# The order of the first pass and its PSUM banks, and the last tile of a hybrid decoder step on Trainium2

## The chip, the cores and the metric

The kernel runs as one program on all 8 cores of one Trainium2 chip. Each core has TensorE (PE, matmuls), ScalarE (ACT), VectorE (DVE), GpSimd (POOL) and SyncE (SP, which here only issues DMAs). The cores work on their own parts of the batch and exchange nothing. The metric is the device time in microseconds (us) of the slowest core, less is better.

## The reference

One layer of a decoder trunk. Per core: one prompt of 2048 rows of width 1024 and 16 samples of 8 rows.

```python
xn = rmsnorm(x, norm_mix_w)
q_pre, f_pre, i_in, og, u_pre, v_pre, g_a, g_b = split(xn @ w_in)   # 4 x 512, 2 x 512, 2 x 1024
fg = lb + (1 - lb) * sigmoid(f_pre)                                 # forget gate, per head 128 keys
o_rec, s_new = hgrn2_recurrence(silu(q_pre), 1 - fg, i_in, log(fg), s_hgrn)   # chunks of 64 rows
o_a = rmsnorm(o_rec * sigmoid(og), hgrn_norm_w)
o_b = chunk_spatial_gate(gelu(u_pre), layernorm(gelu(v_pre)), w_spatial, b_spatial)  # chunks of 128
x = x + (sigmoid(g_a) * (o_a @ w_a_out) + sigmoid(g_b) * (o_b @ w_b_out)) @ w_o
x = x + conv_ffn(rmsnorm(x, norm_ffn_w), w_up, conv_w, conv_b, w_down)
x = x + sigmoid(rmsnorm(x, norm_ple_w) @ w_ple_gate) * (p @ w_ple_proj)
y = rmsnorm(x, final_w)
```

The recurrence needs, per chunk, keys divided and queries multiplied by the accumulated decay. That is what `scan`, `decay`, `e1`, `kt`, `keys`, `qt` and `query2` below work out.

## The kernel before

**Units and stages.** The 2048 prompt rows are four units of 512 rows (0 to 3), each of four tiles of 128 (i = 0 to 3). The 128 sample rows are a fifth unit, "s". Stage 1a, the first pass, goes through the units in the order 0, 1, "s", 2, 3: it normalises x, projects it, and does the recurrence and the spatial gate. Then come the merge (stage 1b, which begins with `gates` in the last lines of the first pass), the up-projection of the ConvFFN, its down-projection with the per-layer embedding, and a tail written out by hand for the last two tiles, HELD = (3, 2) and LAST = (3, 3).

**Order.** Each engine has its own list of calls, written out by hand for stage 1a: TensorE's from L698, ScalarE's from L1111, VectorE's from L1603, GpSimd's from L1999, SyncE's from L2357. An engine works its list off strictly in order. A call waits on semaphores for what it reads, and for the readers of what it overwrites. Nothing else orders the engines.

**Banks.** The 8 PSUM banks are handed out by `B.take` in the cyclic order given to `B.start(FIRST)`, to TensorE's calls in the order of the list. A take waits for the instruction that emptied the bank's last content. So a moved call changes its own bank and all later ones; `FIRST` and the order belong together.

**Calls of the first pass** (unit q, head or group h, tile i):

- `norm(u, k2)` (L427, L428): row sums of squares by matmul, from ScalarE's `sqx(u, k2)` (L887), which squares the loaded x. `rs(u)` (L897, L900) makes the reciprocal root, VectorE's `xn(u, k)` the eight parts of normalised x. `x_load(u)` (L2214, L2216) fetches the x of a unit into the single x buffer, once the eighth `xn` of the unit before it is done. The x of unit 0 comes in parts with the first loads.
- `fq(q, h, 0/1)` (L448) projects f and q of a head; ScalarE follows with `tf` (L926, a tanh), `tq` (L912), `ln(q, h)` (L941); VectorE with `scan`, `mid`; POOL with `decay(q, h)` (L1809 to L1815), `gab`; ScalarE with `gh` (L946) and `e1` (two exponentials, L957 and L961); VectorE with `kt`, `qt`; POOL with `keys(q, h)` (L1830) and `query2(q, h)` (L1841, L1844).
- `key_rows(q, h)` (L500) transposes the keys, `score(q, h)` (L486) multiplies queries by keys, `outer` (L511) adds to the state, `read_out` (L522, L526), `hnorm` (L536).
- `tok(q, i, "i"/"v")` (L460) projects i or v for a tile, 8 matmuls; ScalarE empties the bank with `vt` (L970) or `vg` (L1015, a Gelu). `chan(q, g, "og"/"u")` (L472) projects og or u; `tg`, `uu` (L1022). `spatial` (L553) is the causal mixing matrix. `s_heads` (L568) and `s_tok` (L576) are the projections of the sample unit.
- SyncE: `xn_store`, `ob_store` (L2227), `oa_store`, `rs_store` (L2235) write the first pass's results to HBM.
- ScalarE's functions are in different tables; a change of table is an ACT_TABLE_LOAD. `lb_tanh` and `lb_log` are two tiny calls on the forget gate's lower bound.

**Tail of LAST.** TensorE: `hT` transposes the normalised row halves (L850), `pg` (L863) is the gate's projection in three parts of 512, 256 and 256 columns (24 matmuls), `pp` (L872) the embedding's projection (4 matmuls). ScalarE: `tgate(u, i, n)` (L1219, tanh of each part), `held_sq(1)` (L1248), three squares with row sums (L1278), `y` (L1267 for HELD, L1282 for LAST). VectorE: per part the product `gp` (L1779) and the sum `hg` (L1782), three half-result products `hf` (L1785, L1790), the sum s7 (L1795). POOL: `held_hf(1)` (L2177), small sums h4, h5, s5, s6 (128x1), and two powers (L2195, L2204), the reciprocal roots. SyncE: the last two stores (L2521).

## Time and profile before

| | us |
|---|---|
| runs of the kernel before | 1071.39, 1067.52, 1067.38 (median 1067.52) |
| the profiled execution: its own time | 1062.13 |
| its span, first to last instruction of the slowest core (core 5) | 1060.6 |
| span of the shortest core (core 7) | 1055.3 |
| TensorE busy, core 5 | 1031.3 |
| idle time of TensorE from 0 to 40 us | 10.8 |
| idle time of TensorE from 40 to 260 us | 6.6 |
| start of `hnorm(3)`, near the end of the first pass, core 5 | 245.07 |
| start of the last activation, core 5 | 1054.96 |

The profiled execution is one execution. Its times and those of the runs are two different samples of the same kernel, so a difference worked out in the one is applied to the median of the other. All times of the profile are counted from the span's start. Matmuls are pipelined, and their ends are modelled.

### The profile page before, as it was taken

The numbers are of one execution on the slowest core, as the hardware profiler recorded it, in microseconds if no ns is written. First come the engines' busy times: TensorE is split into PE (matmuls) and PEld (weight loads), VectorE is DVE, ScalarE is ACT, GpSimd is POOL, SyncE is SP. The second block draws the span as 40 slices with busy tenths as digits, with TensorE's granted clock in tenths as the row PEclk, the third lists the DMA queues.
The fourth block names the chain that finished last, engine by engine and source line by source line (L and its number), as shares of the span: only waits on it lengthen the run. The fifth ranks groups of instructions, "written<-read, shape, count | busy, mean of one in ns | idle before, by whom it ended". The sixth has DMA issues, their size and how long they took to land.

```text
span 1060.6 us, 19613 instructions; the slowest of 8 cores (1055.3 to 1060.6 us)
## 1 busy us (share of the span) xinstructions
PE 1031.3 (97%) x5638; PEld 497.2 (47%) x5638; DVE 676.0 (64%) x1116; ACT 534.4 (50%) x1077; POOL 452.0 (43%) x637
## 2 busy tenths in 40 slices
PE   7899899999999999999999999999999999999995
PEld 3344554544444445544444445555444444444442
DVE  5678578975456555537788888899986433333334
ACT  4768689854233232224666665777764222222223
POOL 2526435764246423323543436655443233333332
PEclk9999999999999999999999999999999999999998
DMA  8951362657986568549991314921483557546331
GB/s 176 211 158 38 94 229 88 159 131 148 269 297 211 173 192 230 156 76 232 213 179 40 71 40 104 172 75 41 145 205 100 152 168 152 171 124 174 104 85 60
DMA packets 79064, 154.89 MB, mean 146 GB/s; under 512 B 40048, under 2 KB 46448, under 8 KB 75248
## 3 DMA queue, kind: packets, MB, share of 16 engines
q1 hardware_dynamic: 69312, 115.82, 34.8%
q0 software_dynamic: 9648, 37.82, 21.7%
q8 instruction: 49, 0.80, 0.3%
q14 instruction: 55, 0.45, 0.1%
HBM read 129.59 MB, written 51.10 MB: 170 GB/s over the span
## 4 chain that ended last, share of the span: by engine, by line
PE 86%; ACT 3%; DVE 3%; issue 3%; DMA 3%; POOL 2%; DVEq 0%; SPq 0%; POOLq 0%; ACTq 0%
PE bank L758 29%; PE bank L792 14%; PE bank L623 11%; PE bank L654 6%; PE bank L637 6%; PE bank L804 5%; PE bank L472 3%; PE bank L460 2%; PE bank L448 2%; PE bank L769 2%; DMA arena<-xpT 1%; PE bank L816 1%; DMA arena<-w_fq 1%; PE bank L839 1%; PE bank L683 0%
## 5 line engine op out<-in xcount | busy, mean ns | idle before, releaser
L758 PE MATMUL bank<-arena 128*128 128x512 bf16 x1408 | 307.6, 379 | 0.0
L1664 DVE SCALAR_TENSOR_TENSOR arena<-bank,arena 128x511 f32<-128x511 f32 (+1 forms) x352 | 242.5, 743 | 29.6 <-ACT arena L1166 27.1
L758 PEld LDWEIGHTS bank<-arena 128*128 128x128 bf16 x1408 | 136.9, 98 | 160.9
L2083 POOL TENSOR_TENSOR arena<-arena 128x512 bf16<-128x512 f32 x88 | 112.0, 1272 | 170.6 <-ACT arena L1171 159.8
L792 PE MATMUL bank<-arena 128*128 128x512 bf16 x704 | 154.4, 379 | 0.0
L1166 ACT ACTIVATE arena<-bank,arena 128x512 f32<-128x512 f32 x176 | 135.2, 777 | 0.1
L623 PE MATMUL bank<-arena 128*128 128x512 bf16 (+1 forms) x640 | 130.7, 347 | 0.0
L792 PEld LDWEIGHTS bank<-arena 128*128 128x128 bf16 x704 | 68.9, 98 | 83.1
L1078 ACT ACTIVATE arena<-bank 128x512 f32<-128x512 f32 (+1 forms) x80 | 41.7, 530 | 102.2 <-PE bank L623 102.2
L1962 POOL TENSOR_TENSOR arena<-arena 128x512 bf16<-128x512 f32 (+1 forms) x40 | 46.4, 1160 | 95.6 <-DVE arena L1559 90.1
L623 PEld LDWEIGHTS bank<-arena 128*128 128x128 bf16 x640 | 57.7, 98 | 61.1 <-issue 0.9
L637 PE MATMUL bank<-arena 128*128 128x512 bf16 (+1 forms) x320 | 71.9, 347 | 0.0
L1209 ACT ACTIVATE arena<-arena 128x1024 f32<-128x1024 f32 x17 | 18.0, 1059 | 106.5 <-DVE arena L1701 104.2
L1548 DVE SCALAR_TENSOR_TENSOR arena<-arena 128x512 f32<-128x512 f32 (+1 forms) x40 | 31.4, 786 | 59.0 <-ACT arena L1078 58.7
L1165 ACT ACTIVATE arena<-bank 128x2 f32<-128x2 f32 x176 | 30.2, 171 | 74.0 <-PE bank L758 73.9
L460 PE MATMUL bank<-arena 128*128 128x512 bf16 x256 | 61.9, 393 | 4.4 <-ACT arena L1015 2.5
L654 PE MATMUL bank<-arena 128*128 128x512 bf16 x272 | 60.9, 379 | 0.0
L804 PE MATMUL bank<-arena 128*128 128x512 bf16 x256 | 60.5, 379 | 0.0
L1171 ACT ACTIVATE arena<-arena 128x512 f32<-128x512 f32 x88 | 55.8, 634 | 6.5 <-DVE arena L1672 6.4
L472 PE MATMUL bank<-arena 128*128 128x512 bf16 x256 | 58.0, 379 | 0.7 <-DVE arena L1435 0.7
L448 PE MATMUL bank<-arena 128*128 128x512 bf16 x256 | 57.7, 379 | 1.0 <-DMA arena<-w_fq 1.0
L2141 POOL TENSOR_SCALAR arena<-arena 128x1 f32<-128x1 f32 x32 | 7.1, 222 | 120.8 <-ACT arena L1209 99.8
(250 smaller groups left out, 1413.3 us busy)
## 6 DMA issues: line engine op xcount, KB each, us to landing
arena<-w_up POOLq DMA_DIRECT2D x22, 512.0 KB, 11.3
d_g<-arena SPq DMA_DIRECT2D x20, 512.0 KB, 3.3
arena<-d_g SPq DMA_DIRECT2D x20, 512.0 KB, 5.8
arena<-w_in POOLq DMA_DIRECT2D x8, 1024.0 KB, 21.8
arena<-xp SPq DMA_DIRECT2D x16, 512.0 KB, 6.5
d_h<-arena SPq DMA_DIRECT2D x16, 512.0 KB, 5.1
arena<-d_h SPq DMA_DIRECT2D x16, 512.0 KB, 5.8
y_p<-arena SPq DMA_DIRECT2D x14, 512.0 KB, 3.7
```

Source lines behind the costliest of these rows:

```text
L448: m = e.matmul(p[:, :], wfq[h][:, a, k, :], x[:, k, :], start=k == 0, stop=k == 7)
L460: m = e.matmul(p[:, :], xv[q][:, k, col(i)], wt[:, k, :], start=k == 0, stop=k == 7)
L472: m = e.matmul(p[:, :], wt[:, k, col(h)], xv[q][:, k, :], start=k == 0, stop=k == 7)
L623: m = e.matmul(p[:, 0:n], wt[d // 4][:, k, col(d % 4)], xm[:, k, :], start=k == 0, stop=k == 7)
L637: m = e.matmul(p[:, 0:n], (wav if nm == "a" else wbv)[:, k, col(d)], src[:, k, :], start=k == 0, stop=k == 3)
L654: m = e.matmul(p[:, :], mv[:, d, col(i)], wov[:, d, col(hf, 512)], start=d == 0, stop=d == 7)
L758: m = e.matmul(p[:, :], wup[j][:, k, col(a)], x2v[q][:, k, :], start=k == 0, stop=k == 7)
L792: m = e.matmul(p[:, :], g[:, k, col(i)], vDn[:, k, col(hf, 512)], start=k == 0, stop=k == NJ - 1)
L804: m = e.matmul(p[:, :], RHT[u, i][:, col(k)], vPg[:, k, col(hf, 512)], start=k == 0, stop=k == 7)
L1166: e.activation(out=Y[q, j][:, col(a, 512)], in_=p[:, :], func=AF.Identity, scale=cwc(2, c), bias=cbc(c)).then_inc(*up("a3", "y0", q, j, a))
L1664: s = e.scalar_tensor_tensor(out=ya[:, n:512], in0=B.of("up", q, j, a)[:, 0:512 - n], scalar=cwc(k, c), in1=ya[:, n:512], op0=ALU.mult, op ...
L2083: e.tensor_tensor(out=g[:, col(j % 4, 512)], in0=y[:, 0:512], in1=y[:, 512:1024], op=ALU.mult).then_inc(*up("o3", "g", q, j))
```

## The change

All five call lists of the first pass hold the same calls before and after (220 of TensorE, 231 of ScalarE, 275 of VectorE, 133 of GpSimd, 47 of SyncE), in another order, and `FIRST` (228 takes, before and after) names other banks. One wait moves with them: the keys' last scaling `decayed(0, i)` waits for `gab(0, 3)` at its second call and not its first.

In the tail, TensorE does `pp` ahead of `pg`. ScalarE does `tgate(LAST, 0)` ahead of `held_sq(1)`, the squares in the order 1, 0, 2, `y(HELD, 0)` behind them, and issues the DMA of the last half itself. The sum `hg` of part 0 and the sum s7 move from VectorE to POOL; VectorE makes the halves in the order 1, 2, 0. On POOL two pairs of small sums become one instruction each.

```diff
--- before.py
+++ after.py
@@ -696,37 +696,37 @@
-        fq(0, 1, 1); fq(0, 2, 0); fq(0, 2, 1); fq(0, 3, 0); fq(0, 3, 1); tok(0, 0, "i"); key_rows(0, 0); score(0, 0)
-        tok(0, 1, "i"); key_rows(0, 1); score(0, 1); tok(0, 2, "i"); key_rows(0, 2); score(0, 2); tok(0, 3, "i")
...
-        norm("s", 0); norm("s", 1); fq(1, 1, 1); fq(1, 2, 0); fq(1, 2, 1); fq(1, 3, 0); fq(1, 3, 1); tok(1, 0, "i")
-        chan(1, 0, "og"); key_rows(1, 0); score(1, 0); norm("s", 2); norm("s", 3); hnorm(0); chan(1, 1, "og")
-        chan(1, 0, "u"); key_rows(1, 1); score(1, 1); chan(1, 1, "u"); chan(1, 2, "u"); key_rows(1, 2); score(1, 2)
-        chan(1, 2, "og"); tok(1, 1, "v"); tok(1, 2, "v"); tok(1, 3, "v"); s_heads("f", ("a1", "tf", "s", 0))
-        s_tok("i"); key_rows(1, 3); score(1, 3); tok(1, 1, "i"); outer(1, 0); tok(1, 2, "i"); tok(1, 3, "i")
-        outer(1, 1); outer(1, 2); norm(2, 0); norm(2, 1); outer(1, 3); spatial(1, 0)
...
+        fq(0, 1, 1); fq(0, 2, 0); fq(0, 2, 1); fq(0, 3, 0); fq(0, 3, 1); tok(0, 0, "i"); score(0, 0); tok(0, 1, "i")
+        key_rows(0, 0); key_rows(0, 1); tok(0, 2, "i"); score(0, 1); tok(0, 3, "i"); chan(0, 0, "og")
+        chan(0, 1, "og"); key_rows(0, 2); chan(0, 2, "og"); score(0, 2); key_rows(0, 3); chan(0, 3, "og")
...
+        fq(1, 1, 0); spatial(0, 3); tok(1, 0, "i"); norm("s", 0); norm("s", 1); chan(1, 0, "u"); chan(1, 1, "u")
+        norm("s", 2); hnorm(0); fq(1, 1, 1); fq(1, 2, 0); norm("s", 3); fq(1, 2, 1); fq(1, 3, 0); fq(1, 3, 1)
+        tok(1, 1, "i"); tok(1, 2, "i"); score(1, 0); tok(1, 3, "i"); key_rows(1, 0); chan(1, 2, "u"); score(1, 1)
+        tok(1, 1, "v"); key_rows(1, 1); tok(1, 2, "v"); score(1, 2); key_rows(1, 2); tok(1, 3, "v"); score(1, 3)
+        key_rows(1, 3); norm(2, 0); s_heads("f", ("a1", "tf", "s", 0)); outer(1, 0); chan(1, 0, "og"); outer(1, 1)
+        chan(1, 1, "og"); norm(2, 1); spatial(1, 0); spatial(1, 1); outer(1, 2); outer(1, 3)
...
@@ -852,6 +852,15 @@
             if hf == 0:
                 gate(*HELD, 1)
                 ple(*HELD, 1)
+        for hf in range(2):
+            p, old = B.take(("pp", u, i, hf), ("v4", "gp", u, i, 2 * hf))
...
+            for k in range(2):
+                m = e.matmul(p[:, :], RPT[u, i][:, col(k)], vPp[:, k, col(hf, 512)], start=k == 0, stop=k == 1)
+            m.then_inc(*up("p4", "pp", u, i, hf))
         for n, (lo, hi) in enumerate(((0, 512), (512, 768), (768, 1024))):
...
             m.then_inc(*up("p4", "pg", u, i, n))
-        for hf in range(2):
...
@@ -1108,29 +1108,29 @@
-        lb_tanh(); lb_log(); sqx(0, 0); sqx(0, 1); sqx(0, 2); sqx(0, 3); rs(0); tq(0, 0); tf(0, 0); tf(0, 1)
-        tq(0, 1); tf(0, 2); tq(0, 2); ln(0, 0); ln(0, 1); ln(0, 2); tq(0, 3); gh(0, 0); e1(0, 0); gh(0, 1); tf(0, 3)
...
-        vg(0, 3); tf(1, 0); sqx("s", 0); sqx("s", 1); tq(1, 0); vg(1, 0); ln(1, 0); sqx("s", 2); sqx("s", 3)
-        tf(1, 1); uu(0, 2); uu(0, 3); tf(1, 2); tq(1, 1); tq(1, 2); gh(1, 0); e1(1, 0); ln(1, 1); ln(1, 2); vt(1, 0)
-        tq(1, 3); gh(1, 1); tg(1, 0); e1(1, 1); gh(1, 2); tf(1, 3); e1(1, 2); tg(1, 1); rs("s"); ln(1, 3); rh(0)
-        uu(1, 0); uu(1, 1); gh(1, 3); e1(1, 3); vg(1, 1); vg(1, 2); sqx(2, 0); sqx(2, 1); vg(1, 3); vt(1, 1)
...
+        sqx(0, 0); lb_tanh(); sqx(0, 1); sqx(0, 2); sqx(0, 3); rs(0); tf(0, 0); ln(0, 0); lb_log(); tq(0, 0)
+        tf(0, 1); tq(0, 1); tf(0, 2); ln(0, 1); e1(0, 0); ln(0, 2); tf(0, 3); gh(0, 0); tq(0, 2); tq(0, 3); gh(0, 1)
...
+        sq(0, 1); vg(1, 0); sqx("s", 0); sqx("s", 1); ln(1, 0); uu(0, 2); uu(0, 3); sqx("s", 2); tf(1, 1); sq(0, 2)
+        sq(0, 3); uu(1, 0); uu(1, 1); e1(1, 0); sqx("s", 3); vt(1, 0); gh(1, 0); ln(1, 1); rh(0); rs("s"); tq(1, 1)
+        tf(1, 2); tq(1, 2); e1(1, 1); tf(1, 3); tq(1, 3); vt(1, 1); ln(1, 2); gh(1, 1); ln(1, 3); vt(1, 2); e1(1, 2)
+        gh(1, 2); e1(1, 3); vt(1, 3); gh(1, 3); vg(1, 1); sqx(2, 0); vg(1, 2); vg(1, 3); sqx(2, 1); tg(1, 0)
...
             *up("a4", "hT", 0))
         tgate(*HELD, 1)
+        cuts = ((0, 512), (512, 768), (768, 1024))
+        tgate(u, i, 0, *cuts[0])
         held_sq(1)
-        cuts = ((0, 512), (512, 768), (768, 1024))
-        for n, (lo, hi) in enumerate(cuts):
-            tgate(u, i, n, lo, hi)
-        e.wait_ge(*on("o4", "r2", *HELD))
-        e.wait_ge(*on("o4", "hf", *HELD, 0))
-        e.activation(out=RHF[HELD][:, 0:512], in_=RHF[HELD][:, 0:512], func=AF.Copy,
-                     scale=RST[HELD][:, 5:6]).then_inc(*up("a4", "y", *HELD, 0))
-        for n, (lo, hi) in enumerate(cuts):
-            e.wait_ge(*on("v4", "hg", u, i, n))
+        tgate(u, i, 1, *cuts[1])
+        tgate(u, i, 2, *cuts[2])
+        for n in (1, 0, 2):
+            lo, hi = cuts[n]
+            e.wait_ge(*on("v4" if n else "o4", "hg", u, i, n))
...
             e.activation(out=jk[:, lo:hi], in_=RTG[u, i, n][:, 0:hi - lo], func=AF.Square,
                          accum_out=RST[u, i][:, 2 + n:3 + n], scale=RD).then_inc(*up("a4", "ysq", u, i, n))
+        e.wait_ge(*on("o4", "r2", *HELD))
...
+        e.activation(out=RHF[HELD][:, 0:512], in_=RHF[HELD][:, 0:512], func=AF.Copy,
+                     scale=RST[HELD][:, 5:6]).then_inc(*up("a4", "y", *HELD, 0))
...
+        e.wait_ge(*on("a4", "y", u, i, 0))
+        e.dma_start(out=rows(y_p, y_s, u, i)[:, 0:512], in_=RHF[u, i][:, 0:512]).then_inc(*dma("st_z30", 0))
@@ -1600,34 +1604,34 @@
+        consts(); xb(0); xb(1); lb_diff(); lb_gates(); xb(2); xb(3); xb(4); xb(5); xb(6); xb(7); xn(0, 0); xn(0, 1)
+        xn(0, 2); raw_f(0); xn(0, 3); xn(0, 4); xn(0, 5); xn(0, 6); xn(0, 7); raw_f(1); raw_q(0); scan(0, 0)
+        raw_q(1); tq(0, 0); mid(0, 0); scan(0, 1); qt(0, 0); tq(0, 1); kt(0, 0); mid(0, 1); scan(0, 2); mid(0, 2)
+        kt(0, 1); kh(0, 0); qt(0, 1); tq(0, 2); kh(0, 1); kt(0, 2); sc(0, 0); scan(0, 3); tq(0, 3); qt(0, 2)
...
+        sp(0, 2); mid(1, 0); sp(0, 3); kt(1, 0); vn(1, 0); scan(1, 1); qt(1, 0); xn("s", 0); xn("s", 1); xn("s", 2)
+        xn("s", 3); xn("s", 4); mid(1, 1); xn("s", 5); xn("s", 6); tq(1, 1); xn("s", 7); kt(1, 1); tq(1, 2)
+        qt(1, 1); tq(1, 3); sc(1, 0); scan(1, 2); scan(1, 3); kh(1, 0); mid(1, 2); mid(1, 3); sc(1, 1); qt(1, 2)
...
@@ -1778,26 +1782,23 @@
-            e.wait_ge(*on("v4", "gp", u, i, n))
-            e.tensor_tensor(out=tg, in0=tg, in1=h[:, lo:hi], op=ALU.add).then_inc(*up("v4", "hg", u, i, n))
+            if n > 0:
+                e.wait_ge(*on("v4", "gp", u, i, n))
+                e.tensor_tensor(out=tg, in0=tg, in1=h[:, lo:hi], op=ALU.add).then_inc(*up("v4", "hg", u, i, n))
...
-        for n, (lo, hi) in enumerate(cuts):
-            e.wait_ge(*on("v4", "hg", u, i, n))
+        for n in (1, 2, 0):
+            lo, hi = cuts[n]
+            e.wait_ge(*on("v4" if n else "o4", "hg", u, i, n))
...
-        st = RST[u, i]
-        e.wait_ge(*on("a4", "ysq", u, i, 2))
-        e.wait_ge(*on("o4", "s6"))
-        e.tensor_scalar(out=st[:, 7:8], in0=st[:, 4:5], scalar1=st[:, 6:7], scalar2=None, op0=ALU.add).then_inc(
-            *up("v4", "s7"))
...
@@ -1852,7 +1853,7 @@
-            if i == 0:
+            if i == (1 if q == 0 else 0):
+        first_loads(); decay(0, 0); gab(0, 0); decay(0, 1); keys(0, 0); query2(0, 0); gab(0, 1); decay(0, 2)
+        keys(0, 1); query2(0, 1); gab(0, 2); keys(0, 2); decay(0, 3); keys(0, 3); gab(0, 3); decayed(0, 1)
...
+        ob(0, 1); decay(1, 0); ob(0, 2); ob(0, 3); ms(1, 0); keys(1, 0); gab(1, 0); decay(1, 1); query2(1, 0)
...
@@ -2181,26 +2182,28 @@
-        e.wait_ge(*on("a4", "ysq", *HELD, 0))
-        e.tensor_scalar(out=sh[:, 4:5], in0=sh[:, 2:3], scalar1=EPS, scalar2=None, op0=ALU.add).then_inc(
-            *up("o4", "h4"))
         e.wait_ge(*on("a4", "hsq", u, i))
         rstd4(u, i, 0, 1, 4.0 * EPS, "r1")
         held_hf(1)
+        e.wait_ge(*on("a4", "ysq", *HELD, 0))
         e.wait_ge(*on("a4", "ysq", *HELD, 1))
-        e.wait_ge(*on("o4", "h4"))
-        e.tensor_scalar(out=sh[:, 5:6], in0=sh[:, 3:4], scalar1=sh[:, 4:5], scalar2=None, op0=ALU.add).then_inc(
-            *up("o4", "h5"))
+        e.tensor_scalar(out=sh[:, 5:6], in0=sh[:, 2:3], scalar1=sh[:, 3:4], scalar2=epsc[:, 0:1], op0=ALU.add,
+                        op1=ALU.add).then_inc(*up("o4", "h5"))
...
+        tg = RTG[u, i, 0]
+        e.wait_ge(*on("v4", "gp", u, i, 0))
+        e.wait_ge(*on("v4", "h", u, i, 0))
+        e.tensor_tensor(out=tg, in0=tg, in1=RH[u, i][:, 0:512], op=ALU.add).then_inc(*up("o4", "hg", u, i, 0))
+        e.wait_ge(*on("a4", "ysq", u, i, 1))
         e.wait_ge(*on("a4", "ysq", u, i, 0))
-        e.tensor_scalar(out=st[:, 5:6], in0=st[:, 2:3], scalar1=EPS, scalar2=None, op0=ALU.add).then_inc(
-            *up("o4", "s5"))
-        e.wait_ge(*on("a4", "ysq", u, i, 1))
-        e.wait_ge(*on("o4", "s5"))
-        e.tensor_scalar(out=st[:, 6:7], in0=st[:, 3:4], scalar1=st[:, 5:6], scalar2=None, op0=ALU.add).then_inc(
-            *up("o4", "s6"))
-        e.wait_ge(*on("v4", "s7"))
+        e.tensor_scalar(out=st[:, 6:7], in0=st[:, 2:3], scalar1=st[:, 3:4], scalar2=epsc[:, 0:1], op0=ALU.add,
+                        op1=ALU.add).then_inc(*up("o4", "s6"))
+        e.wait_ge(*on("o4", "s6"))
+        e.wait_ge(*on("a4", "ysq", u, i, 2))
+        e.tensor_scalar(out=st[:, 7:8], in0=st[:, 4:5], scalar1=st[:, 6:7], scalar2=None, op0=ALU.add).then_inc(
+            *up("o4", "s7"))
+        e.wait_ge(*on("o4", "s7"))
         e.tensor_tensor(out=st[:, 7:8], in0=st[:, 7:8], in1=negh[:, 0:1], op=ALU.pow).then_inc(*up("o4", "r2", u, i))
@@ -2354,13 +2357,13 @@
    -        early_load(); ident_load(); x_load(1); consts_late(); xn_store(0); x_load("s"); xn_store(1); oa_store(0)
-        ob_store(0, 0); ob_store(0, 1); ob_store(0, 2); ob_store(0, 3); rs_store(0); x_load(2); xn_store("s")
-        ob_store(1, 0); ob_store(1, 1); consts_s(); ob_store(1, 2); consts_s2(); xn_store(2); ob_store(1, 3)
...
+        early_load(); ident_load(); x_load(1); consts_late(); xn_store(0); x_load("s"); xn_store(1); ob_store(0, 0)
+        ob_store(0, 1); ob_store(0, 2); x_load(2); ob_store(0, 3); oa_store(0); ob_store(1, 0); ob_store(1, 1)
+        rs_store(0); consts_s(); ob_store(1, 2); xn_store("s"); consts_s2(); x_load(3); s_stores(); ob_store(1, 3)
...
-            for hf in (1, 0):
+            for hf in (1, 0) if t == HELD else (1,):
                 e.wait_ge(*on("v4" if hf else "a4", "y", u, i, hf))
                 e.dma_start(out=y[:, col(hf, 512)], in_=RHF[t][:, col(hf, 512)]).then_inc(
```

## Rows read from the trace of the kernel before

**Rows 1.** The page's first section: busy us, share of the span, instructions

```profile
PE 1031.3 (97%) x5638; PEld 497.2 (47%) x5638; DVE 676.0 (64%) x1116; ACT 534.4 (50%) x1077; POOL 452.0 (43%) x637
```

**Rows 2.** Span and mean granted TensorE clock of each core

```profile
core 5: 1060.6 us, clock 0.992
...
core 7: 1055.3 us, clock 0.994
```

**Rows 3.** TensorE's waits, 0 to 260 us, core 5: sum, times, longest

```profile
PE bank L500 <- POOL arena L1830: 3.6, 2, 2.9
...
PE bank L500 <- POOL arena L1809: 1.0, 1, 1.0
```

**Rows 4.** Chain that ended last, core 5: start, us, what

```profile
245.07 0.86 PE bank L536 x4
...
1054.96 0.72 ACT arena L1282
```

**Rows 5.** The same chain, core 7

```profile
239.75 0.86 PE bank L536 x4
...
1049.63 0.72 ACT arena L1282
```

**Rows 6.** Timeline of TensorE, core 5: start, us, work, [idle before, releaser]

```profile
37.44 0.38 PE L500 MATMUL bank<-arena 128*128 128x128 bf16 x4 [2.93 <-POOL arena L1830]
...
44.04 1.89 PE L460 MATMUL bank<-arena 128*128 128x512 bf16 x8
...
119.41 5.30 PE L460 MATMUL bank<-arena 128*128 128x512 bf16 x16 [2.47 <-ACT arena L1015]
```

**Rows 7.** Timeline of ScalarE at the start, core 5

```profile
8.12 1.06 ACT L887 ACTIVATE arena<-arena 128x1024 bf16<-128x1024 f32 x1 [1.81 <-DMA arena<-xpT]
...
27.91 1.28 ACT L941 ACT_TABLE_LOAD   x1
29.21 2.23 ACT L941 ACTIVATE arena<-arena 128x512 f32<-128x512 f32 x3
...
34.25 0.72 ACT L961 ACTIVATE arena<-arena 128x512 f32<-128x512 f32 x1
```

**Rows 8.** Timeline of POOL at the start, core 5

```profile
35.07 0.76 POOL L1815 TENSOR_TENSOR arena<-arena 128x8 f32<-128x8 f32 x1
...
36.13 1.06 POOL L1830 TENSOR_TENSOR arena<-arena 128x256 bf16<-128x256 bf16 x1
...
39.08 1.06 POOL L1830 TENSOR_TENSOR arena<-arena 128x256 bf16<-128x256 bf16 x1
```

**Rows 9.** Timelines of SyncE and ScalarE, 100 to 120 us, core 5

```profile
104.32 0.33 SPq L2216 DMA_DIRECT2D arena<-xpT  x1
...
116.78 2.00 ACT L887 ACTIVATE arena<-arena 128x1024 bf16<-128x1024 f32 x2 [5.29 <-PE bank L460]
```

**Rows 10.** The same two places, core 7

```profile
103.95 0.33 SPq L2216 DMA_DIRECT2D arena<-xpT  x1
...
112.24 2.00 ACT L887 ACTIVATE arena<-arena 128x1024 bf16<-128x1024 f32 x2 [1.13 <-DMA arena<-xpT]
```

**Rows 11.** Window 120 to 140 us, core 5: engines' busy us, TensorE clock, DMA share, GB/s

```profile
120.00:140.00 20.00, 19.72 (x181) 12.37 (x180) 14.41 (x23) 15.26 (x25) 10.78 (x13) 0.92 0.16 50
```

**Rows 12.** Timelines of TensorE, ScalarE, VectorE and POOL in the tail, core 5

```profile
1044.93 3.63 PE L863 MATMUL bank<-arena 128*128 128x512 bf16 x24 [0.75 <-DVE arena L1771]
...
1047.12 1.15 ACT L1219 ACTIVATE arena<-bank,arena 128x512 f32<-128x512 f32 x2
...
1052.46 0.42 ACT L1278 ACTIVATE arena<-arena 128x256 bf16<-128x256 f32 x1 [0.35 <-DVE arena L1782]
...
1049.11 0.69 DVE L1779 SCALAR_TENSOR_TENSOR arena<-arena,bank 128x512 f32<-128x512 f32 x1 [2.77 <-PE bank L872]
...
1046.54 1.27 POOL L2177 TENSOR_TENSOR arena<-arena 128x512 f32<-128x512 f32 x1 [1.84 <-DVE arena L1752]
...
1054.25 0.56 POOL L2204 TENSOR_TENSOR arena<-arena 128x1 f32<-128x1 f32 x1 [0.88 <-DVE arena L1795]
```

185 lines of the change are left out of this document (85 added, 100 removed), and 12 rows, old and new, of the table FIRST.

## The prediction, made before the changed kernel had been run

> **What bounds the kernel now.** I read the page first: TensorE is busy 97% of the span, every other engine at most 64% [rows 1]. The change leaves TensorE's work the same, 220 calls of the first pass and the 28 matmuls of the last tile's two projections, so it can only win idle time of TensorE, stretches at a lower clock, and what comes behind the last matmul.
>
> The cores come next. They differ by 5.3 us, core 5 with 1060.6 the longest and core 7 with 1055.3 the shortest [rows 2], though they do the same. The chain that ended last says where that arises. On core 5 `hnorm(3)` (L536) starts at 245.07 and the last activation (L1282) at 1054.96 [rows 4], 809.89 apart; on core 7 it is 239.75 and 1049.63 [rows 5], 809.88 apart. So from the end of the first pass on the cores run alike to a hundredth, and the whole difference was made before 245. The kernel's time is the first pass of the slowest core, plus a stretch that this change touches only in its last 10 us, plus the end. TensorE stands still for 10.8 us in the first 40 (mostly for first loads, which stay) and for 6.6 us from there to 260.
>
> Then the waits of TensorE. Of the 6.6 us, two stand out: 2.47 us before the `tok` at 119.41, for ScalarE's `vg` (L1015) [rows 6], and 1.04 for POOL's `decay` (L1809), before `key_rows(1, 0)` at 94.22 [rows 3]. The timeline shows more beside the first: the 16 matmuls after it took 5.30 us, where 8 take 1.89 and start 1.73 after one another [rows 6], so 16 take 3.45 at full clock; 1.85 were lost at half clock, and the window 120 to 140 has a granted clock of 0.92 [rows 11]. Wait and clock cost core 5 together 4.3 us; core 7 has neither. That is most of the 5.3 between them.
>
> Why is `vg` late? ScalarE stood 5.29 us before its two `sqx(2, k)` at 116.78 [rows 9]. The row names TensorE as releaser, but on core 7 the same pair waits for the x load and starts at 112.24 [rows 10], and on both cores `x_load(2)` was issued at 104 [rows 9, 10]. So the load took 12.4 us to land on core 5 and 8.3 on core 7, and `vg(1, 3)`, which frees the bank that `tok(1, 2, "i")` takes, is queued behind the squares.
>
> **The change, part 1: the start, +1.0 (0 to +2.5).** TensorE waits 2.93 us at `key_rows(0, 0)`, started at 37.44, for `keys(0, 0)` on POOL [rows 6, 8]. That chain sets the start, and the new ScalarE list alters it. `sqx(0, 0)` now comes ahead of `lb_tanh`, which puts two table loads of 1.28 [rows 7] between it and `sqx(0, 1)`: `sqx(0, 1)` at 12.1 and not 9.6, `rs(0)` done at 17.5 and not 16.6. `fq` doesn't need that (the projections run on the x that isn't normalised yet). VectorE's raw f is ready at about 20.5, before and after. From there I sum the new list, with 1.28 for a load, 0.6 to 0.75 for an activation of 128x512 and 1.4 for `e1` (two exponentials) [rows 7]: load and `tf` 22.4, load and `ln(0, 0)` 24.4, then load and `tq` (its input comes at 25.1) 27.0, `tf`, `tq`, `tf` 28.8, load and `ln(0, 1)` 30.9, `e1(0, 0)` 32.3, `ln(0, 2)` 33.1, load and `tf(0, 3)` 35.0, `gh(0, 0)` 35.2. In all four loads and not three ahead of `gh(0, 0)`, but `ln(0, 0)` ran earlier. On POOL `decay(0, 1)`, 0.76 to 1.1 [rows 8], gets ahead of `keys(0, 0)`, which ends at 37.5 (before 37.2). `score(0, 0)` now is the first to wait, as long as `key_rows` did, and `keys(0, 1)` comes behind `query2`, `gab` and `decay(0, 2)`. In the trace the two `keys` start 2.95 apart [rows 8]; with a decay between them and `kt(0, 1)` later on VectorE I get 42.6 for its end. `key_rows(0, 1)`, now only two `tok` behind, waits for it: a second wait of 1.4 to 2.7 us. Since four short calls move behind, `tok(0, 3, "i")` starts at 44.8, before 44.04 [rows 6]. I take +1.0 at `outer(0, 0)`. The lower bound is 0 (the later waits of this chain, 0.7 of the 3.6 in [rows 3], are won back), the upper 2.5 (a second wait as long as the first, 2.93, less the 0.4 that the first calls gained).
>
> By a rule of the Trainium skill, ScalarE: Activation LUTs, section What ACT_TABLE_LOAD costs, each switch costs 1.28 us of load and about 1.38 of drain, 2.66 together. The row shows a load at 27.91 and the next activation at 29.21 [rows 7], 1.30 later, so no drain, and the measurement decides. By the page the one load more ahead of `gh(0, 0)` would make the start 1.4 worse, and the sum below -3.0 and not -4.4.
>
> **Part 2: what is removed, -5.3.** `key_rows(1, 0)` is moved behind three `fq` and three `tok`, 9 us of TensorE work, and its `decay` isn't, so the 1.04 go. The 2.47 and 1.85 go if the x of unit 2 is there in time. `x_load(2)` no longer stands behind `oa_store(0)`, `ob_store(0, 3)` and `rs_store(0)` in SyncE's list. It still waits for `xn("s", 7)`, and that comes earlier: 11 calls of VectorE are taken from ahead of it, and `rs("s")` loses two `e1`, five tanh and an `ln` from ahead of it (it gets `rh(0)` and two `uu`). I get `xn("s", 7)`, and the issue, at 99.4 (98 to 100) and not 104.32, so x lands at 107.7 to 111.8 by the two latencies above.
>
> **Part 3: what takes its place, +1.2 (0 to 3.9).** `norm(2, 0)` is wanted earlier too: two `chan` of og, three `outer`, `spatial` and others that stood ahead of it are now behind, 9.4 us of work, which puts it at about 112.5. Ahead of `sqx(2, 0)` ScalarE now has `e1(1, 2)`, `e1(1, 3)`, `vt`, `gh` and `vg(1, 1)`, which by the same prices end at 112.5, so `sqx(2, 0)` ends at 113.8. `keys(1, 3)`, behind `gh(1, 3)`, ends at 113.9, and `key_rows(1, 3)` is wanted at about 112. So the wait for a load becomes a wait for ScalarE or POOL, 0 to 2.0 us, the upper end 3.9 with a spell at half clock as in [rows 6]. I take 1.2, nearer to the bare wait: at half clock TensorE was found after a wait of 2.47 here, and the 1.04 at 94.22 left the next stretch at full clock.
>
> **Part 4: the rest of the pass, +0.8 (0 to 3).** `x_load(3)` goes at 135.5 and not at 141.93: no wait hung on it. The other waits of before, 3.1 us in pieces of at most 0.7, may go or stay. Against that, 220 calls got new banks. Tight are `s_heads("q")`, whose bank is `chan(1, 1, "og")`'s, ended 1.4 us before; GpSimd's weights for the merge, which wait for `fq(3, 3, 1)` with `keys(3, 0)` behind them; and `gates(0, 0)`, ahead of which ScalarE must have emptied a late `chan`. The upper bound is one more wait of the size of 2.93 [rows 6]. One more table load, 1.28, lies beside idle time of ScalarE, which is busy 50% [rows 1].
>
> First pass: +1.0 - 5.3 + 1.2 + 0.8 = -2.3.
>
> **Part 5: the tail, -2.0 (-1.0 to -2.4).** `pg` starts at 1044.93 after 0.75 us of idle time for VectorE's copy of the transposed half [rows 12]. `pp` needs nothing of that half, and its 4 matmuls, 4 x 0.216 = 0.86, fill that gap. So `pp` is there before `pg` ends and not 0.9 after. Part 0 of the gate is done at 1046.8, its tanh at 1047.4, now ahead of `held_sq(1)`; `gp` of part 0 starts at 1047.5, before 1049.11 [rows 12]. On POOL `held_hf(1)` runs until 1047.81, then h5 and its power to 1049.2, then the sum `hg` of part 0: 128x512, as `held_hf(1)`, 1.27 [rows 12], until 1050.5. Meanwhile VectorE makes `gp` and `hg` of part 1 by 1049.6 and of part 2 by 1050.5. The squares follow in the order 1, 0, 2, the last with its sum done at 1052.0; before, it started at 1052.46 and was done at 1053.0 [rows 12]. One small sum less stands between it and the power: s7 until 1052.35 and power until 1052.95, where the power ran from 1054.25 to 1054.81 [rows 12]. Before, s7 also stood behind three `hf` on VectorE. `y` then starts at 1053.1 and not 1054.96 [rows 4]: -1.86. The last store is issued by ScalarE right behind its `y` and no longer behind another issue of SyncE (0.33 each [rows 9]): about -0.2 more, rounded to -2.0. The lower gain, -1.0, is if POOL's `hg` is as late as 1051.5 and the squares wait for it; the higher one, -2.4, counts the issue in full and the small sums at 0.2.
>
> The Trainium skill, DMA: Bandwidth & Descriptors, section Issuing engines are not separate DMA queues, says that a DMA issued by another engine runs on the same 16 DMA engines and saves only issue time. No row here shows a DMA of ScalarE; by the page the gain is the one issue, and it changes no term.
>
> **The sum.** -2.3 - 2.0 = -4.3; with the working's decimals, -4.4. The profiled execution's own time, 1062.13 with a span of 1060.6 and 1.5 around it, becomes 1057.7. The runs' median lies 5.4 above that execution, which I take to stay: 1067.5 - 4.4 = 1063.1. About 0.5% (5.3 us) is what a measurement of this kernel can tell from no change.
>
> **The rivals.**
>
> - *All of it works, 1060.3 (chance 0.22).* The start costs nothing, no new wait arises: -5.3 - 2.0 = -7.3. For it: core 7, which has x 4 us earlier, is 5.3 shorter with the order of before. Against it: ScalarE's `e1(1, 3)` and POOL's `keys(1, 3)` end after they are wanted.
> - *The order only moves the waits, 1065.5 (0.18).* Start, `keys(1, 3)`, a half-clock spell and bank waits take back all 5.3; the tail is left, -2.0. This is also the case in which the new order does not do what it says. For it: new waits at their upper bounds, 2.5 + 3.9, would be more than what goes.
> - *x of unit 2 is late, 1069.1 (0.10), slower.* If `xn("s", 7)` is not earlier, `x_load(2)` is issued at 104.3 and lands at 116.7 as on core 5, while `norm(2, 0)` is wanted at 112.5 and not at 121. The first square ends at 117.8: a wait of 5.3 and 1.85 at half clock, 7.15 where 4.3 was. Sum: +1.0 - 1.0 + 2.8 + 0.8 - 2.0 = +1.6. It decides from an issue later than 102 with core 5's latency. Against it: what was taken from ahead of `xn("s", 7)`.
> - *The forecast, 1063.1 (0.50)*, own range 1061 to 1065.
>
> **How the numbers follow.** The range holds the first three cases and part of the fourth: 1058 is -7.3 with the tail at -2.4 and the small waits gone too (-2), 1070 the late load and 1 us. Faster by over 0.5% (below 1062.2): nearly all of the first rival and a fourth of the forecast, 0.21 + 0.12 = 0.33. Slower by over 0.5% (above 1072.8): only with several waits on the late load, or one at half clock that no row shows, 0.07. Within: 0.60.
>
> **What would show it.** Start: TensorE waits twice, for `keys(0, 0)` and `keys(0, 1)`, and `norm(1, 0)` is later by 0 to 2.5. Middle: `x_load(2)` at 98 to 100, no idle time of ScalarE before `sqx(2, 0)`, no wait for L1015, a wait at `key_rows(1, 3)` of at most 2. `hnorm(3)` on core 5 at 242.8. Tail: from `hnorm(3)` to the last activation 808.0 and not 809.9. The prediction is wrong if the cores' first passes still differ by 5 us, if bank waits of over 1 us stand after 140, or if `hg` on POOL ends after 1051.

## The result, and the profile after

The changed kernel took 1072.07 us (median of 8 runs, 1070.66 to 1074.44), the kernel before in as many runs 1067.67: ratio 1.0039, interval 1.0022 to 1.0057. It is slower by about 4 us, less than the 0.5% named ahead, but clearly so, and outside the range of the prediction (1058 to 1070). The forecast was 4.4 us faster.

Spans and granted clock of the cores after; core 4 is the slowest and is shown below where nothing else is said:

```profile
core 0: 1062.6 us, clock 0.990
...
core 4: 1071.5 us, clock 0.983
```

In this execution cores 4 to 7 took 810.1 to 812.2 us from `hnorm(3)` to the last activation and cores 0 to 2 took 804.1; the four slower ones each had six spells of 5 to 8 us at a granted clock of 0.81, between 506 and 806 us (in the median the same four were the longer ones in each of these eight runs of the change). A second profile of the same kernel (below) has 804.1 to 804.8 on all eight cores, so that part of the difference between the two spans is not explained by the change.

The chain of the slowest core, against [rows 4, 5]:

```profile
250.59 1.73 PE bank L623 x8
...
255.77 0.86 PE bank L536 x4
```

`hnorm(3)` started at 245.07 on the slowest core before and starts at 255.77 now. But not all of this is loss. The new list has `gates(0, 0)` (the L623 and L637 pieces from 250.59) ahead of `hnorm(3)`, which I had not taken off; with that, the rigid stretch behind it is 5.18 us shorter (809.88 before, 804.70 with the new first pass alone). Less these 5.18, the first pass is 5.5 us longer on the slowest core.

TensorE's waits from 40 to 240 us, core 4 (sum, times, longest), against [rows 3]:

```profile
PE bank L553 <- DVE arena L1425: 3.0, 2, 1.7
PE bank L500 <- POOL arena L1831: 2.7, 2, 2.5
PE bank L486 <- POOL arena L1831: 1.6, 1, 1.6
PE bank L427 <- ACT arena L887: 1.4, 2, 1.0
PE bank L486 <- ACT arena L1015: 0.8, 1, 0.8
PE bank L448 <- DVE arena L1301: 0.7, 1, 0.7
```

The 2.5 us for L1015 and the 1.0 for L1809 are gone, as forecast. In their place stand five others and several small ones. The timelines of TensorE say where:

```profile
38.03 0.39 PE L486 MATMUL bank<-arena 128*128 128x64 bf16 x8 [2.62 <-POOL arena L1831]
...
42.83 0.38 PE L500 MATMUL bank<-arena 128*128 128x128 bf16 x4 [2.45 <-POOL arena L1831]
...
113.07 0.39 PE L486 MATMUL bank<-arena 128*128 128x64 bf16 x8 [1.61 <-POOL arena L1831]
...
124.58 0.72 PE L553 MATMUL bank<-arena 128*128 128x128 bf16 x8 [1.72 <-DVE arena L1425]
...
192.77 0.39 PE L486 MATMUL bank<-arena 128*128 128x64 bf16 x8 [0.79 <-ACT arena L1015]
197.88 0.72 PE L553 MATMUL bank<-arena 128*128 128x128 bf16 x8 [1.27 <-DVE arena L1425]
```

The first two are the two waits of the start that I had worked out (at 37.6 and 42.6). The others are at `score(1, 2)`, `spatial(1, 0)`, a score of unit 2 and its first `spatial`. In the middle, SyncE, ScalarE and POOL on core 4:

```profile
101.73 0.33 SPq L2219 DMA_DIRECT2D arena<-xpT  x1
```

```profile
109.54 0.63 ACT L957 ACTIVATE arena<-arena 128x512 f32<-128x512 f32 x1 [2.74 <-DVE arena L1340]
...
114.81 1.05 ACT L887 ACTIVATE arena<-arena 128x1024 bf16<-128x1024 f32 x1
...
119.01 0.60 ACT L1015 ACTIVATE arena<-bank 128x512 f32<-128x512 f32 x1 [2.67 <-DVE arena L1425]
```

```profile
105.82 1.43 POOL L1831 TENSOR_TENSOR arena<-arena 128x256 bf16<-128x256 bf16 x1 [6.29 <-ACT arena L946]
```

`x_load(2)` goes out 2.6 us sooner than in [rows 9] (at 97.2 to 101.7 on the eight cores, where I had 98 to 100) and `sqx(2, 0)` (L887, 114.81) no longer waits for x. But the recurrence and the layernorm of v now come just in time or late: `e1(1, 2)` waits 2.74 for VectorE's `mid`, `keys(1, 1)` came 6.29 us after POOL's last work, `vg(1, 3)` waits 2.67 for a `vn`.

The start, ScalarE and TensorE, core 4, against [rows 7]:

```profile
8.39 1.28 ACT L887 ACT_TABLE_LOAD   x1 [8.39 <-DMA arena<-xpT]
...
18.84 0.63 ACT L900 ACTIVATE arena<-arena 128x512 f32<-128x512 f32 x1
```

```profile
10.88 0.59 PE L427 MATMUL bank<-arena 128*128 128x512 bf16 x1 [3.56 <-ACT arena L887]
```

And the tail, core 4, the timelines of TensorE, ScalarE, VectorE and POOL, against [rows 12]:

```profile
1056.50 3.63 PE L872 MATMUL bank<-arena 128*128 128x512 bf16 x24
...
1062.53 0.63 ACT L1276 ACTIVATE arena<-arena 128x512 bf16<-128x512 f32 x1 [0.61 <-POOL arena L2197]
...
1065.88 0.72 ACT L1284 ACTIVATE arena<-arena 128x512 f32<-128x512 f32 x1 [1.42 <-POOL arena L2207]
```

```profile
1061.70 0.97 DVE L1787 TENSOR_TENSOR arena<-arena 128x256 f32<-128x256 f32 x1
...
1062.99 1.35 DVE L1796 TENSOR_TENSOR arena<-arena 128x256 f32<-128x256 f32 x3
```

```profile
1061.01 1.38 POOL L2197 TENSOR_TENSOR arena<-arena 128x512 f32<-128x512 f32 x1
1063.43 1.07 POOL L2200 TENSOR_SCALAR arena<-arena 128x1 f32<-128x1 f32 x1 [1.05 <-ACT arena L1276]
```

From `pg` to the last activation it is now 9.38 us and was 10.03 [rows 12, 4].

### The profile page after: what moved, and what is told of

The parts are those of the page before. It is cut to its first block, busy times and chain, and to the rows that moved or that the text cites. A ratio compares the mean times of both kernels' runs of the same rounds, so it can differ in the third digit from the quotient of the medians.

```text
span 1071.5 us, 19505 instructions; the slowest of 8 cores (1060.6 to 1071.5 us)
## 1 busy us (share of the span) xinstructions
PE 1032.7 (96%) x5531; PEld 500.3 (47%) x5638; DVE 673.4 (63%) x1114; ACT 532.8 (50%) x1078; POOL 448.2 (42%) x637
## 4 chain that ended last, share of the span: by engine, by line
PE 88%; issue 3%; DVE 3%; ACT 2%; POOL 2%; DMA 1%; POOLq 0%; DVEq 0%; ACTq 0%
PE bank L758 29%; PE bank L792 14%; PE bank L623 11%; PE bank L654 5%; PE bank L637 5%; PE bank L804 5%; PE bank L472 4%; PE bank L460 3%; PE bank L448 3%; PE bank L769 2%; PE bank L816 1%; DVE arena L1301 1%; PE bank L839 1%; PE bank L568 1%; DMA arena<-xpT 1%
## 5 line engine op out<-in xcount | busy, mean ns | idle before, releaser
L623 PE MATMUL bank<-arena 128*128 128x512 bf16 (+1 forms) x626 | 129.4, 346 | 0.8 <-issue 0.2
L623 PEld LDWEIGHTS bank<-arena 128*128 128x128 bf16 x640 | 57.7, 98 | 60.9 <-issue 0.9
L637 PE MATMUL bank<-arena 128*128 128x512 bf16 (+1 forms) x315 | 71.3, 346 | 0.3
L1726 DVE SCALAR_TENSOR_TENSOR arena<-arena 128x1024 f32<-128x1024 f32 x15 | 19.3, 1285 | 60.1 <-POOL arena L2145 60.1
```

Of the source, the lines that this page charges most:

```text
L623: m = e.matmul(p[:, 0:n], wt[d // 4][:, k, col(d % 4)], xm[:, k, :], start=k == 0, stop=k == 7)
L637: m = e.matmul(p[:, 0:n], (wav if nm == "a" else wbv)[:, k, col(d)], src[:, k, :], start=k == 0, stop=k == 3)
```

## The experiments

Below, "h" is the start of `hnorm(3)` as the chain shows it, as the mean over the eight cores and on the slowest, and for every kernel with the new TensorE order 5.18 is already taken off. "Tail" is from `pg` to the last activation; it was the same to 0.02 us on all cores of a run. The ratios are against the kernel before on the same chip, with the 95% interval; the rows come from several chips.

| kernel | h mean | h slowest | tail | ratio |
|---|---|---|---|---|
| before (its profile) | 242.8 | 245.1 | 10.02 | |
| the change (its profile) | 247.3 | 250.6 | 9.39 | 1.0039 (1.0022 to 1.0057) |
| the change again | 246.4 | 248.9 | 9.39 | 1.0055 (1.0016 to 1.0093) |
| new first pass alone | 247.2 | 250.2 | 10.02 | 1.0040 (1.0009 to 1.0070) |
| new tail alone | 241.8 | 244.0 | 9.39 | 0.9978 (0.9945 to 1.0011) |
| before, `vg` ahead of the squares | 240.9 | 242.3 | 10.02 | 0.9993 (0.9961 to 1.0025) |
| the same, new tail, sum on VectorE | 241.9 | 243.7 | 9.18 | 0.9986 (0.9958 to 1.0015) |
| new tail, `hf` held back | 241.4 | 243.2 | 9.46 | |
| change, `decay` ahead of `keys` | 248.0 | 249.7 | 9.39 | 1.0101 (1.0044 to 1.0157) |
| change, `lb_tanh` first | 250.0 | 251.2 | 9.39 | 1.0182 (1.0135 to 1.0230) |
| change, `gh` early | 248.2 | 250.7 | 9.39 | 1.0071 (1.0043 to 1.0100) |
| change, start of before | 245.9 | 248.0 | 9.39 | 1.0070 (1.0026 to 1.0113) |
| mended | 245.1 | 248.2 | 9.18 | 1.0049 (1.0010 to 1.0088) |
| mended, readers moved back | 244.1 | 246.0 | 9.18 | 1.0007 (0.9971 to 1.0042) |

The intervals are wide, often as wide as the effects, so the verdicts rest on the traces more than on the ratios. The kernel with `hf` held back was profiled without enough runs for a ratio.

**The change again.** No edit.

> The changed kernel once more, beside the kernel before on one chip. In its first profile the four cores of die 1 lost 2 to 12 us behind the first pass, in spells at a lower granted clock between 480 and 760 us, which the kernel before had not. Theory A, the order does it (the cores reach the dense stages at other times): the same spells again on die 1, ratio 1.004. Theory B, that was the chip or the hour: no spells behind 260 us, the slowest core is longer by the first pass alone, +5 us less 0.6 of the tail, ratio 1.002 to 1.005 all the same, and the distance from hnorm(3) to the last activation is 804.1 on all eight cores.

Theory B. The stretch behind `hnorm(3)` was 804.06 to 804.84 on all cores, and the slowest spans, 1063.8, are spread over both halves of the chip. The loss is in the first pass.

**The new first pass alone, the new tail alone.** The hunks of the diff for the one or the other, nothing else.

> The kernel before with the changed orders and banks of the first pass and the tail of before. Theory: all of the loss is here, ratio 1.005 (1.003 to 1.008), hnorm(3) on the slowest core, less the gates call now ahead of it, 1 to 9 us later than before, with waits at score(0, 0), key_rows(0, 1), score(1, 2), spatial(1, 1) and in unit 2. Rival (the loss comes of the tail or of both together): ratio below 1.002.

> The kernel before with the changed tail alone. Theory A (the tail gains what the first profile of the change shows): from the tail's pg to the last activation 9.4 us and not 10.0, so -0.6 and the issue of the last store, -0.3: ratio 0.999 (0.997 to 1.001). Rival (my prediction's -2.0 holds and the change of the first pass hid it): 8.2 us and ratio 0.998. The trace tells them apart, the ratio hardly.

All of the loss is in the first pass. Its h is 247.0 in the mean over the three profiles with the new lists, and 242.0 over the three with the old ones (before, the new tail alone, and the new tail with `hf` held back): 4.9 us. The tail gains 0.63 in every profile, a third of what I had predicted.

Two calls divide the first pass, since the same calls of TensorE stand ahead of them in both lists: `fq(1, 0, 0)` and `fq(2, 0, 0)`. In the mean over the same three and three profiles they start at 72.3 and 138.6 with the old lists, at 72.9 and 140.9 with the new. So of the 4.9 us, 0.7 arise ahead of the first call, 1.6 between the two, and 2.6 from the second to `hnorm(3)`, where it is 103.0 to 104.0 us on each of the 24 old cores and 105.5 to 107.1 on each of the 24 new.

**One call of ScalarE moved in the kernel before.**

```diff
-        uu(1, 0); uu(1, 1); gh(1, 3); e1(1, 3); vg(1, 1); vg(1, 2); sqx(2, 0); sqx(2, 1); vg(1, 3); vt(1, 1)
+        uu(1, 0); uu(1, 1); gh(1, 3); e1(1, 3); vg(1, 1); vg(1, 2); vg(1, 3); sqx(2, 0); sqx(2, 1); vt(1, 1)
```

> The kernel before with one call of ScalarE moved: vg(1, 3), which empties a bank that TensorE wants, ahead of the two squares that wait for the x of unit 2. Theory (the wait of 2.47 us and the half clock behind it came only of vg standing behind the squares): on the cores where x lands late, no wait for L1015 at 119 and no fall of the clock at 120 to 140, cores 1, 2, 5 and 6 4 to 5 us shorter, so the slowest core -2.5 to -4, ratio 0.996 to 0.998, and all cores within 3 us of each other. Rival (the squares' own reader, norm(2, 0) at 125, waits instead, or vt behind them is the next to be late): the wait moves to L427 or to the vt of tok(1, 1), ratio 0.999 to 1.001.

The diagnosis was right. Core 5, TensorE's waits and the window, against [rows 6, 11]:

```profile
125.86 0.38 PE L522 MATMUL bank<-arena 128*128 128x128 bf16 x4 [0.22 <-POOL arena L1858]
155.47 0.38 PE L427 MATMUL bank<-arena 128*128 128x512 bf16 x1 [1.04 <-ACT arena L887]
```

```profile
120.00:140.00 20.00, 19.70 (x205) 13.33 (x203) 15.44 (x23) 17.48 (x30) 9.66 (x11) 1.00 0.31 86
```

The wait for `vg` is gone on all eight cores with one call moved, and so is the fall of the clock. The fall alone would show little: in the two other profiles of the old order it is on no core either, though the wait is there on 12 of the 16. On core 5 a part comes back 30 us later, as a wait of 1.0 us at `norm(3, 0)` for `sqx(3, 0)` that was 0.2 before; in the mean over the cores idle time from 140 to 200 us is 2.0 and not 1.5. h is 1.9 us better than in the first profile and 0.5 to 0.9 better than in the two others with the old order, but a second kernel with the same move (below, the tail) has 241.9, no better than they. The wait is gone, the gain in h is at most 1 us, and in the ratio nothing is to be told.

**POOL: `decay(1, 2)` ahead of `keys(1, 1)`, in the change.**

```diff
-        keys(1, 1); gab(1, 1); decay(1, 2); decay(1, 3); keys(1, 2); gab(1, 2); gab(1, 3); query2(1, 1); keys(1, 3)
+        decay(1, 2); keys(1, 1); gab(1, 1); decay(1, 3); keys(1, 2); gab(1, 2); gab(1, 3); query2(1, 1); keys(1, 3)
```

> The changed kernel with one call of POOL moved: decay(1, 2) ahead of keys(1, 1) and gab(1, 1), which took 1.43 and 1.11 us beside VectorE's two scans. Theory (the two new waits of unit 1, 1.60 us at score(1, 2) and 1.62 at spatial(1, 0), are one chain: late decay(1, 2), mid, e1(1, 2), then keys(1, 2) and on ScalarE vg and the layernorm of v behind it): e1(1, 2) starts 1 to 1.4 us earlier, both waits shrink by 0.8 to 1.4 each on every core, hnorm(3) 1.5 to 2.5 us earlier, ratio against the kernel before 1.002 to 1.004. Rival (each wait has its own cause): score's wait shrinks alone, or keys(1, 1) is now late for key_rows(1, 1), a new wait of about 1 us; spatial's stays at 1.6.

TensorE's waits, core 4:

```profile
108.82 0.39 PE L486 MATMUL bank<-arena 128*128 128x64 bf16 x8 [1.55 <-POOL arena L1831]
113.16 0.39 PE L486 MATMUL bank<-arena 128*128 128x64 bf16 x8 [0.27 <-POOL arena L1831]
124.58 0.77 PE L553 MATMUL bank<-arena 128*128 128x128 bf16 x8 [1.67 <-DVE arena L1425]
```

This is what the rival said. The wait moved one score ahead, to the keys that were now second, and `spatial` waits as before: 3.49 in sum, 3.3 without the edit.

**ScalarE: `gh(1, 1)` early, in the change.**

```diff
-        tf(1, 2); tq(1, 2); e1(1, 1); tf(1, 3); tq(1, 3); vt(1, 1); ln(1, 2); gh(1, 1); ln(1, 3); vt(1, 2); e1(1, 2)
+        tf(1, 2); tq(1, 2); e1(1, 1); gh(1, 1); tf(1, 3); tq(1, 3); vt(1, 1); ln(1, 2); ln(1, 3); vt(1, 2); e1(1, 2)
```

> The changed kernel with one call of ScalarE moved: gh(1, 1), 0.2 us and with the exponential's table still loaded, directly behind e1(1, 1) and no longer behind two tanh pairs, vt and ln(1, 2) with their two table loads. POOL stood 6.3 us for it. Theory (the two waits of unit 1 at score(1, 2) and spatial(1, 0) come down from one late keys(1, 1), with which POOL's decay(1, 2), then mid, e1(1, 2) and vg are late): keys(1, 1) starts at least 2 us earlier, TensorE's idle time from 100 to 140 falls from 3.3 to 0.5 to 2.0 us on all cores, hnorm(3) 1.3 to 2.8 earlier. Rival (VectorE's own row of work up to vn bounds spatial(1, 0)): the wait at score(1, 2) goes, that at spatial stays or grows, idle time 2.7 to 3.3.

POOL and TensorE, core 1:

```profile
102.13 0.62 POOL L1831 TENSOR_TENSOR arena<-arena 128x256 bf16<-128x256 bf16 x1 [3.35 <-DVE arena L1363]
...
106.32 0.96 POOL L1810 COPY arena<-arena 128x1 f32<-128x1 f32 x1 [2.97 <-DVE arena L1333]
```

```profile
111.90 0.39 PE L486 MATMUL bank<-arena 128*128 128x64 bf16 x8 [1.16 <-POOL arena L1831]
123.36 0.72 PE L553 MATMUL bank<-arena 128*128 128x128 bf16 x8 [1.65 <-DVE arena L1425]
```

`keys(1, 1)` did come 3 us sooner, and took 0.62 and not 1.43. It bought 0.4 us, since `decay(1, 2)` then waits for the scan, and this for `ln(1, 2)`. Idle time from 100 to 140 was 2.8 to 3.3 on the cores, as the rival had it. Two edits within the helpers' lists had moved single calls and left nearly the whole sum of the waits. That suggested something that neither touched: when TensorE hands out the projections, and when it wants the results.

**The start.** First ScalarE's half alone, then both halves.

```diff
-        sqx(0, 0); lb_tanh(); sqx(0, 1); sqx(0, 2); sqx(0, 3); rs(0)
+        lb_tanh(); sqx(0, 0); sqx(0, 1); sqx(0, 2); sqx(0, 3); rs(0)
...
-        consts(); xb(0); xb(1); lb_diff(); lb_gates(); xb(2)
+        consts(); lb_diff(); lb_gates(); xb(0); xb(1); xb(2)
```

> The changed kernel with lb_tanh ahead of sqx(0, 0) as before. Theory (the start is set by the chain of unit 0 over ScalarE, and the two table loads behind sqx(0, 0) delay its fourth square and rs(0) by about 1 us): rs(0) ends 0.5 to 1.5 earlier, keys(0, 0) and keys(0, 1) 0 to 1 earlier, the two waits of the start together 0 to 1 us shorter, ratio 1.003 to 1.005. Rival (rs(0) is set by the x loads, not by ScalarE): keys(0, 0) at the same time to 0.3 us and nothing changes.

> The changed kernel with the order of the very start as before on both engines: lb_tanh ahead of the first square on ScalarE, and lb_diff and lb_gates ahead of the first two xb on VectorE (with ScalarE's half alone undone, lb_tanh stood behind xb's wait for x, and rs(0) came 3 us later). Theory (the table load of the first square, 1.28 us, no longer beside the wait for x, makes the start late and at half clock on cores whose x comes late, rs(0) 18.2 to 19.6 there): rs(0) ends between 15.4 and 17.8 on all cores as in every run with the order of before, no core in a second group, hnorm(3) on the slowest core 1 to 3 us earlier, ratio against before 1.002 to 1.004. Rival (x itself landed later): rs(0) still falls in two groups.

The half undone (the first hunk alone) made it worse by 3 us: `lb_tanh` needs `lb_diff`, which the change had put behind `xb(0)` and `xb(1)`, and these wait for x. ScalarE on core 0 of that kernel:

```profile
9.46 1.28 ACT L1058 ACT_TABLE_LOAD   x1 [9.46 <-DVE arena L1521]
```

With both halves undone, core 5, whose x came last of the eight:

```profile
3.32 1.28 ACT L1058 ACT_TABLE_LOAD   x1 [3.32 <-DVE arena L1521]
...
8.50 1.06 ACT L887 ACTIVATE arena<-arena 128x1024 bf16<-128x1024 f32 x1 [2.17 <-DMA arena<-xpT]
...
16.58 0.63 ACT L900 ACTIVATE arena<-arena 128x512 f32<-128x512 f32 x1
```

So `rs(0)` ends at 17.2, and between 15.9 and 17.2 on the eight cores. With the change it ended in two groups: 16.2 to 17.0 where x came early, 18.2 to 19.6 where it came late (13 of 24 cores in the change twice and its first pass alone). In five profiles with the old start it was between 15.4 and 17.8 on all 40 cores. How it comes about is in the rows of the section above: the table load of the first square, 1.28 us, now begins only when x is there. TensorE waits 3.56 us for it, and its first matmuls then run at half clock, 0.63 where 0.38 is usual, which delays the sums that the fourth square and `rs` wait for. How much of it is the load and how much the clock, no run tells apart. `fq(1, 0, 0)` starts at 71.7 in the mean, where it was 72.9 with the change and 72.3 before, and h got 1.0 us better. The ratio, 1.0070, lies outside what I expected.

**Mended, and with the readers moved back.** The mended kernel is the change with the start of before, `gh(1, 1)` early and the tail's first sum on VectorE. On top of it, seven calls of TensorE's list moved by 2 to 4 us of work, each with its bank:

```diff
-        score(1, 2); key_rows(1, 2); tok(1, 3, "v"); score(1, 3)
+        tok(1, 3, "v"); score(1, 2); key_rows(1, 2); score(1, 3)
...
-        spatial(1, 0); spatial(1, 1); outer(1, 2); outer(1, 3); s_heads("q", ...)
+        outer(1, 2); outer(1, 3); s_heads("q", ...); spatial(1, 0); spatial(1, 1)
...
-        fq(3, 0, 0); score(2, 3); fq(3, 0, 1); fq(3, 1, 0); spatial(2, 0); spatial(2, 1); key_rows(2, 3)
-        spatial(2, 2); fq(3, 1, 1)
+        fq(3, 0, 0); fq(3, 0, 1); score(2, 3); fq(3, 1, 0); key_rows(2, 3); fq(3, 1, 1); spatial(2, 0)
+        spatial(2, 1); spatial(2, 2)
```

> Both edits on the changed kernel, and in the tail the sum hg of part 0 back on VectorE. If both theories hold, the first pass of the slowest core is 2.5 to 5 us shorter than in the change and the tail 0.2: ratio 0.9995 to 1.002, not clearly faster than the kernel before, since some 2 to 3 us of waits in unit 2 and 3 are left. If neither holds 1.004.

> The mended kernel with a few TensorE calls moved by 2 to 4 us of work, each with its bank: tok(1, 3, v) ahead of score(1, 2) and key_rows(1, 2); spatial(1, 0) and (1, 1) behind s_heads(q); score(2, 3) behind fq(3, 0, 1); spatial(2, 0) and (2, 1) behind fq(3, 1, 1). Theory (the new TensorE order asks for keys and the normalised v of unit 1 and 2 sooner after their projections than the three engines between can make them: 15.6 us and not 25 from the last fq of unit 1 to score(1, 3), 7 and not 15 from the last tok v to spatial(1, 0)): the waits at these four places, 1.2, 1.65, 0.8 and 1.2 us, go by 3 to 4.5 in sum and nothing takes their place, hnorm(3) 3 to 4.5 us earlier than in the mended kernel (248.1 to 253.2), ratio 0.998 to 1.001. Rival (VectorE and ScalarE as a whole are behind here, so a moved reader only moves the wait): new waits at the next readers, hnorm(3) less than 1.5 earlier.

The mended kernel fell short of its expectation: h on the slowest core is 0.7 to 2.4 us better than in the three profiles of the change's first pass and not 2.5 to 5, and the ratio 1.0049 and not at most 1.002.

TensorE's waits with the readers moved back, core 0 (the line numbers are 6 lower):

```profile
112.69 0.39 PE L480 MATMUL bank<-arena 128*128 128x64 bf16 x8 [1.47 <-POOL arena L1824]
...
186.49 1.89 PE L442 MATMUL bank<-arena 128*128 128x512 bf16 x8 [0.96 <-ACT arena L975]
199.42 3.61 PE L442 MATMUL bank<-arena 128*128 128x512 bf16 x16 [2.06 <-DVE arena L1314]
```

In unit 1 the theory holds for the readers that were moved: the wait of 1.65 at `spatial(1, 0)` is gone without a new one, and that of 1.17 at `score(1, 2)` too. The 1.47 that stand now are at `score(1, 3)`, the next reader, which I had left where it was. Idle time from 100 to 140 fell from 2.9 to 1.5 in the mean, and from `fq(1, 0, 0)` to `fq(2, 0, 0)` it is 65.2 us, against 67.9 in the mended kernel, 66.3 in the old order and 65.0 there with `vg` moved: unit 1 is mended. In unit 2 it doesn't: the waits of 0.79 and 1.26 (core 0) became 0.96 and 2.06 at `fq` calls, one of them moved forward by me, and the idle time from 140 to 200 rose from 3.4 to 4.6. From `fq(2, 0, 0)` to `hnorm(3)` it is now 107.4 us, 106.0 in the mended kernel and 103.4 in the old order, so what loss is left stands there. h is 1.1 us better, less than 1.5, so in the sum the rival was right. Ratio 1.0007: nothing is gained over before.

**The tail.** In one kernel two of VectorE's three `hf` products wait for POOL's s6; in the other the sum `hg` of part 0 stays on VectorE.

```diff
+            if n != 1:
+                e.wait_ge(*on("o4", "s6"))
             e.wait_ge(*on("a4", "hsq", u, i))
...
-            if n > 0:
-                e.wait_ge(*on("v4", "gp", u, i, n))
-                e.tensor_tensor(out=tg, in0=tg, in1=h[:, lo:hi], op=ALU.add).then_inc(*up("v4", "hg", u, i, n))
+            e.wait_ge(*on("v4", "gp", u, i, n))
+            e.tensor_tensor(out=tg, in0=tg, in1=h[:, lo:hi], op=ALU.add).then_inc(*up("v4", "hg", u, i, n))
```

> The tail of the change on the kernel before, with two of VectorE's three hf products held back until POOL's sum s6 is done. Theory (s6, 1.07 us where other sums of 128x1 take 0.2 to 0.4, is stretched by VectorE's products beside it): s6 takes 0.2 to 0.4 us; the products then run beside s7 and the power and stretch these instead, so that from pg to the last activation it is 8.7 to 9.4 us (9.39 without the edit). Rival (the sum of two column adds with a scalar is long by itself): s6 stays at 1.0 or more with VectorE idle.

> The kernel before with vg(1, 3) moved ahead of the two squares, the tail of the change, and in it the sum hg of part 0 back on VectorE. Theory (the sum on POOL cost more than it gave, since it waits there for the power of HELD, takes 1.38 us and stretches VectorE's last sum beside it to 0.97): from pg to the last activation 8.6 to 8.9 us and not 9.39, all cores; with the moved vg the ratio is 0.996 to 0.998 against the kernel before. Rival (VectorE's queue is then the bound and the last square comes as late): 9.2 to 9.5.

POOL's s6 and s7 with `hf` held back, core 0:

```profile
1048.28 0.38 POOL L2202 TENSOR_SCALAR arena<-arena 128x1 f32<-128x1 f32 x1 [1.05 <-ACT arena L1276]
1048.88 1.04 POOL L2206 TENSOR_SCALAR arena<-arena 128x1 f32<-128x1 f32 x1 [0.23 <-ACT arena L1276]
```

s6 fell from 1.07 to 0.38 us with no product of VectorE beside it, and s7 rose from 0.28 to 1.04 with two beside it. So the small sums are stretched by VectorE's work, and the tail is no shorter (9.46). With the sum on VectorE the tail is 9.18, 0.2 better than the change and not the 0.5 to 0.8 expected, just below the rival's 9.2 to 9.5: the squares come sooner, but s6 meets the products again (1.16 us). This kernel, with the moved `vg`, has the ratio 0.9986 (0.9958 to 1.0015), the new tail alone 0.9978; neither is clearly faster than before, and no kernel here is.

## Why the prediction was wrong

**The diagnosis of the kernel before was right.** The cores differ in the first pass alone; the wait for `vg` was caused by ScalarE's queue, which one call moved in the old order shows; `x_load(2)` went out sooner, about when I had it; both waits went. The half clock did not go with them: in the three profiles of the new order 6 of 24 cores have a spell of it between 121 and 130 us, in the three of the old 3 of 24. And the spread that I wanted gone stayed: the cores' first passes still differ by 4.8 to 4.9 us in each of the new three.

**The step that failed is part 3 with part 4, "what takes its place" and "the rest of the pass".** I had +1.2 and +0.8. Measured in TensorE's idle time, old order without the moved `vg` against new: about 1.5 against 3.4 us from 100 to 140, 1.5 against 3.5 from 140 to 200, 0.9 against 1.6 from 200 to 260. That is 4.6 us more, though the wait for `vg`, 1.1 us of the 1.5 on average, is gone in it: new waits of 5 to 6 us stand where I had 2.0. I had looked for banks and single neighbours ("Tight are ..."), and had checked only `norm(2, 0)` and `keys(1, 3)` against their producers; at neither did TensorE wait, while it did at `score(1, 2)` and `spatial(1, 0)`. In unit 1 what counts is the distance on TensorE from a projection to its reader. Before, core 5, and after, core 0:

```profile
89.56 1.89 PE L460 MATMUL bank<-arena 128*128 128x512 bf16 x8
...
105.68 5.34 PE L460 MATMUL bank<-arena 128*128 128x512 bf16 x24
...
114.60 0.40 PE L486 MATMUL bank<-arena 128*128 128x64 bf16 x8
...
126.16 0.38 PE L553 MATMUL bank<-arena 128*128 128x128 bf16 x4
```

```profile
98.63 3.62 PE L460 MATMUL bank<-arena 128*128 128x512 bf16 x16
...
112.48 1.89 PE L460 MATMUL bank<-arena 128*128 128x512 bf16 x8
114.25 0.39 PE L486 MATMUL bank<-arena 128*128 128x64 bf16 x8
...
123.20 0.72 PE L553 MATMUL bank<-arena 128*128 128x128 bf16 x8 [1.62 <-DVE arena L1425]
```

From the end of the last `fq` of unit 1 to `score(1, 3)` it was 25.0 us (89.6 to 114.6) and is 15.6 now (98.6 to 114.25). Without the wait that each holds, 1.04 and 1.60, that is 24.0 and 14.0 us of TensorE's work. From the last `tok` v of unit 1 to `spatial(1, 0)` it was 15.3 us, 11.0 without the wait for `vg` and the half clock, and is 7.3 up to the new wait. The work of three engines lies between. Moving the readers of unit 1 back removed the waits at those that were moved and left one at the reader that wasn't. In unit 2 it only exchanged waits, so distance alone is not shown to be the cause there. What makes the stretch from `fq(2, 0, 0)` to `hnorm(3)` 2.6 us longer, over half of the loss, is left open; no run isolates it. Part 4, which I had at +0.8, covers about this stretch.

**Part 2 was mis-sized for the kernel.** The 4.3 us of core 5 are not what the slowest core gains. Over three profiles of the old order idle time from 100 to 140 ran from 0.3 to 2.7 us, the clock's fall coming on some cores only; most of it went with the one call, and h was at most 0.9 us better than in another profile of the old order on the same chip, and 0.5 worse on a second chip. Part of it came back from 140 to 200 us, 0.5 to 0.8 in the mean.

**Part 1, the start,** had the two waits at the right times, but the price hangs on when x comes: on cores with early x the first keys are there mostly 2 us sooner than before, and the two waits are 2.1 to 4.3 us together; on those with late x they come about as before, and the two are 3.4 to 5.2, where the wait at `key_rows(0, 0)` was 2.6 in the mean before. At `fq(1, 0, 0)` the mean over three and three profiles is 0.7 later, near my +1.0. But the slowest core starts it at 75.4 and 75.5 in two of the three new profiles, over 3 us behind the old mean of 72.3 and so beyond my 2.5 (in the first of these 0.7 of it is a spell at a granted clock of 0.81, in which 31 matmuls took 7.75 us and not 7.07). Undoing the new order of the very start gave 1.0 in h.

**Part 5, the tail,** had -2.0 (at least -1.0) and gained 0.63. `pp` in the gap, the gate's first tanh and `gp` came within 0.3 us of what I had worked out. The two terms that failed are the sum on POOL, 1.38 us ended 5.9 us after `pg` (I had 5.6), and s6, for which my sum leaves under 0.4 and which took 1.07. The last activation starts 1.2 us later after `pg` than I had it; 0.3 of that is there when the last square ends, and 0.8 more come in the two small sums. The trace of before has its sum of that place at 1.03 us, beside the same products of VectorE; I had not used that row. The gain of the last store was not isolated.

**The rivals.** The slower one named a late x of unit 2, and x was not late. The one that came nearest is "the order only moves the waits", at 0.18; it was right in kind (waits at other places took back what was won) and still ended at -2.0, because I let them take back 5.3 us and no more. And the mark I gave for `hnorm(3)`, 242.8, left out the `gates` call that the new list puts ahead of it.

## What to carry to other kernels

In a hand-ordered pipeline, measure for every pair of producer and reader on the bound engine how much work lies between them before and after. In unit 1 here the readers that had come nearer waited, mending the chain of the other engines call by call moved the wait, and moving the readers back removed it. Before a large re-ordering, try the one call that stands at the head of the named wait: here it took away the wait that was the main reason for the whole re-ordering, and showed that it was worth less than 1 us. And a call that fetches a table of ScalarE belongs into the idle time ahead of the data, together with all that it waits for on other engines.

## What the runs showed of the hardware

- POOL's time depends on what VectorE does beside it, which the two tail kernels show by moving the one against the other. The same product of 128x256 bf16 (`keys`) took 0.61 to 0.64 us at most places, 0.93 beside products of VectorE, and 1.43 beside two scans; a sum of 128x1 took 0.28 to 0.38 alone and 1.04 to 1.16 beside tensor products of VectorE. VectorE's own sum of 128x256 took 0.42, and 0.97 beside POOL's sum of 128x512. The Trainium skill, SBUF — State Buffer, section SBUF: two separate sides, says that the two engines share a port pair which one instruction holds for its whole length while the other blocks, if VectorE's has two inputs in SBUF and GpSimd's reads SBUF. The products and sums here have two, and the rows agree in that an instruction of either engine was seen to be longer beside one of the other; whether one blocks the other whole they do not show.
- A single wait did not always bring half clock. In the first profile of the change a wait of 3.52 us on core 0 was followed by eight matmuls in 3.60 us and not 1.89; on core 4 a wait of 2.62 by eight in 1.89, and the next, of 2.45, by eight in 2.87. At `spatial(1, 0)` the wait was 1.6 to 1.7 us on all 24 cores of the new order, and a spell at half clock of 3.4 us followed on 6 of them.
- From the tail's `pg` to the last activation an execution is the same on all eight cores to 0.02 us, so a tail edit of 0.2 us can be read from one profile, where the ratio's interval is 3 us to either side.
